# All expert pairs ahead of all split blocks, the first pair's weights fetched ahead, and the second block's token list made by TensorE

**Profiler page.** How to read it: one execution, slowest core, us unless ns; L and a number is a source line. 1 busy time by engine, 2 the same in 40 slices (tenths; PEclk the granted TensorE clock), 3 DMA queues, 4 the chain that set the end, 5 groups by cost and what they waited for, 6 DMA issues and landing times.

```text
span 2141.9 us, 25185 instructions
## 1 busy us (share of the span) xinstructions
PE 1901.3 (89%) x9480; PEld 1354.5 (63%) x9480; DVE 1155.8 (54%) x1197; ACT 834.1 (39%) x871; POOL 170.6 (8%) x161
## 2 busy tenths in 40 slices
PE   6999899999998999688878787787899999999981
PEld 6775688888888777574423222232568888888870
DVE  5965463232345755882201111100569999999985
ACT  5346353232243343361100000000357777777761
POOL 1010000000000030140000000000001111111102
PEclk9999999999999999599999999999999999999995
DMA  6468328322236332389999999999999999999965
GB/s 204 167 201 317 134 83 300 99 98 99 99 99 161 103 133 81 129 280 377 400 420 419 418 418 421 422 422 422 417 402 377 393 380 396 376 393 379 393 245 206
DMA packets 142662, 604.11 MB, mean 282 GB/s; under 512 B 18114, under 2 KB 19009, under 8 KB 111073
## 3 DMA queue, kind: packets, MB, share of 16 engines
q1 hardware_dynamic: 120928, 541.10, 65.4%
q0 software_dynamic: 12400, 42.65, 5.6%
q10 hardware_dynamic: 9264, 19.40, 2.7%
HBM read 564.15 MB, written 38.96 MB: 282 GB/s over the span
## 4 chain that ended last, share of the span: by engine, by line
PE 39%; DMA 18%; DVE 7%; issue 2%; ACT 2%; SPq 1%; POOL 0%; DVEq 0%; ACTq 0%; POOLq 0%
PE ps L2218 9%; PE ps L2220 9%; PE ps L2219 9%; DMA ring<-in_exp_w_gu 9%; PE ps L2714 8%; DMA scr<-in_exp_w_gu 4%; DMA ring<-in_exp_w_down 4%; DMA scr<-in_exp_w_down 1%; PE ps L2661 1%; PE ps L2653 1%; DVE split L1949 1%; SPq L648 1%; DVE scr L2171 1%; DVE actT L1949 1%; PE ps L2641 1%
## 5 line engine op out<-in xcount | busy, mean ns | idle before, releaser
L2714 PE MATMUL ps<-scr 128*64 128x512 f32 x1152 | 274.3, 621 | 66.8 <-DMA scr<-in_exp_w_gu 48.0
L2714 PEld LDWEIGHTS ps<-scr 128*64 128x64 f32 x1152 | 92.9, 142 | 237.4 <-issue 237.1
L1431 DVE TENSOR_TENSOR split<-ring,split 128x2048 fp32r<-128x2048 f32 x54 | 123.8, 2292 | 199.8 <-ACT split L932 199.4
L2067 DVE TENSOR_SCALAR scr<-ps 128x1024 f32<-128x1024 f32 x26 | 31.7, 1221 | 343.9 <-PE ps L2714 343.9
L2218 PE MATMUL ps<-split,spare 128*128 128x512 f32 x440 | 176.0, 400 | 12.9 <-DVE spare L2050 7.5
L2218 PE MATMUL ps<-actT,split 128*128 128x512 f32 (+1 forms) x480 | 174.6, 364 | 8.1 <-issue 6.0
L2714 PE MATMUL ps<-ring,scr 128*64 128x512 f32 x576 | 141.5, 635 | 45.2 <-DMA ring<-in_exp_w_gu 24.1
L932 ACT ACTIVATE split<-ring 128x2048 fp32r<-128x2048 f32 x54 | 103.2, 1912 | 200.4 <-PE ps L2220 189.6
L1949 DVE TENSOR_TENSOR split<-scr,split 128x2048 fp32r<-128x2048 f32 x68 | 154.6, 2293 | 46.7 <-ACT split L1224 46.7
L2218 PE MATMUL ps<-split,actT 128*128 128x512 f32 x448 | 176.9, 395 | 2.0 <-DVE scr L1908 1.5
L2219 PE MATMUL ps<-split,actT 128*128 128x512 f32 x448 | 175.6, 392 | 0.0
(11 more groups left out here) (481 smaller groups left out, 3592.0 us busy)
## 6 DMA issues: line engine op xcount, KB each, us to landing
scr<-in_exp_w_gu SPq DMA_DIRECT2D x192, 1024.0 KB, 9.5
ring<-in_exp_w_gu SPq DMA_DIRECT2D x88, 1024.0 KB, 9.2
scr<-in_exp_w_down SPq DMA_DIRECT2D x88, 1024.0 KB, 10.4
ring<-in_exp_w_down SPq DMA_DIRECT2D x52, 1024.0 KB, 9.7
plain<-in_ada_w SPq DMA_DIRECT2D x24, 1024.0 KB, 6.7
ring<-in_w_in SPq DMA_DIRECT2D x18, 1024.0 KB, 6.5
ring<-in_w_ff_in SPq DMA_DIRECT2D x16, 1024.0 KB, 5.3
ring<-in_w_ff_out SPq DMA_DIRECT2D x16, 1024.0 KB, 4.9
```

Of the source, the lines that this page charges most:

```text
L1431: tt(r32(part(n, 1)), piece(n % 2), part(n, 0), ALU.subtract).then_inc(S("split_ready"), 1)
L2067: ts(sw_g, ps[:, 0:2, :].rearrange("p n d -> p (n d)"), SWI_LIMIT, None, ALU.min).then_inc(S("sw_gate"), 1)
L2714: ins = mm(ps[half, bank, :], stat[:, half], w[h][:, x, :], start=first and x < 2, stop=True, skip_group_check=True)
```

**Starting point.**

| what | value |
|---|---|
| median of 3 runs | 2139.14 us |
| the profiled execution's own time | 2143.7 us |
| its span | 2141.9 us |
| granted clock of TensorE, mean | 0.955 |
| TensorE busy | 1901.3 us (89%) |
| VectorE busy | 1155.8 us (54%) |
| ScalarE busy | 834.1 us (39%) |
| read from HBM | 564.15 MB |

**Reference program.**

```python
def moe_ffn(h, router_w, router_b, w_gu, b_gu, w_down, b_down):
    logits = (xt @ router_w + router_b).astype(f32)
    top_val, top_idx = lax.top_k(logits, TOP_K)          # 4 of 32 experts for each token
    gate = jax.nn.softmax(top_val, axis=-1)
...
    def expert_block(args):
        xblk, e = args
        gu = xblk @ w_gu[e] + b_gu[e]
        g, up = gu[:, :D_FF_2], gu[:, D_FF_2:]
        g = jnp.minimum(g, SWIGLU_LIMIT)
        up = jnp.clip(up, -SWIGLU_LIMIT, SWIGLU_LIMIT)
        act = (up + 1.0) * (g * jax.nn.sigmoid(SWIGLU_ALPHA * g))
        return act @ w_down[e] + b_down[e]
```

**Modification.** Experts 0 and 1 now share pair block 0, with 64 rows each, and nine pairs and twelve split blocks follow; the blocks for rows over the limits stay last. Of block 0's 16 gate and up pieces, 8 go into a buffer of their own (`plain`, which held other weights earlier in the kernel) and 8 through the ring. The list of block 1 is made by 16 products that compare every token's slot numbers with the places of the block; it no longer depends on expert 1. Some small tiles take the place of tiles no longer used. The diff, cut to its core:

```diff
-
-SMALL = 18
-PAIRS = SMALL // 2
-LARGE = NE - 2 - SMALL
-RESUME = 2 + PAIRS
+EVEN = 9
+LARGE = NE - 2 - 2 * EVEN
+RESUME = 1 + EVEN
 FIXED = RESUME + LARGE
 MAX_EXTRA = 20
 MAX_BLOCKS = FIXED + MAX_EXTRA
...
         gsum, posf = view(15648, NT), view(15656, NT * TOPK)
+        posf_1 = view(15672, NT * TOPK)
         tok_f, in_first, slots_f = view(15704, NT), view(15712, NT, 2), view(15744, P)
+        may_first = view(15720, NT, 2)
...
-        first_idx = sb("first_idx", [P, 2], I32)
+        slot_idx = gla_g[:, 32:33].bitcast(I32)
+        first_idx = gla_g[:, 33:35].bitcast(I32)
+        takes_1 = (view(1024, 2 * NT, P), view(3072, 2 * NT, P))
...
+
+
+        OPENING, AHEAD = (0, 1, 2, 3, 8, 9, 14, 15), (4, 5, 6, 7, 10, 11, 12, 13)
+
+        def ahead(y):
+
+            n = AHEAD.index(y)
+            return plain[:, n * PIECE:(n + 1) * PIECE]
+
+
+
+
+        pairs_all = 16 + 24 * (RESUME - 1)
+        in_order = [("pair", n) for n in (*OPENING, *range(16, pairs_all))]
+        pair_end = len(in_order)
+        in_order += [("split", n) for n in range(8)] + [("pair", pairs_all + n) for n in range(8)]
+        in_order += [("split", n) for n in range(8, 20)]
...
+            if known(b, 0):
+                return opening_place(b, y) % RAW
             return (pair_start_of(b)[1] + y) % RAW
...
             sp.wait_ge(S("split_ready"), len(pieces))
-            for x in range(2):
-                load_part(0, x, 0)
+            def first_gates(some):
+
+                for y in some:
+                    if y in OPENING:
+                        load_gate(0, y, y % 2)
+                    else:
+                        sp.dma_start(ahead(y), a["exp_w_gu_2"][0, y % 2, y // 2 * P:(y // 2 + 1) * P, :])\
+                            .then_inc(S(f"x_ada_or_ahead_in{AHEAD.index(y) // 2}"), 16)
+
+            first_gates(range(2))
             full(sp, ("pm", 1, 1))
-            for x in range(2, 4):
-                load_part(0, x, 0)
+            first_gates(range(2, 4))
+            full(sp, ("wo", 2, NT - 1, 1))
+            first_gates(range(4, 8))
             full(sp, ("lg", NT - 1))
+            first_gates(range(10, 14))
             sp.wait_ge(S("xs_stored"), 16 * NT)
-            for x in range(4, 8):
-                load_part(0, x, 0)
-            for x in range(12):
-                load_part(1, x, 1 if x < 8 else 0, None if x < 8 else x - 8)
+            first_gates((8, 9, 14, 15))
             sp.wait_ge(S("blocks_known"), 1)
             n_blocks = FIXED + sp.value_load(blk_e[0:1, 63:64], min_val=0, max_val=MAX_EXTRA)
-            load_gates(2)
-            for x in range(4):
-                load_part(2, x, 1, x)
-            load_gates(3)
-            load_downs(2, 3, 16)
-            with sp.Fori(4, RESUME) as b:
+            load_gates(1)
+            load_downs(0, 1, 16)
+            with sp.Fori(2, RESUME) as b:
                 load_gates(b)
                 load_downs(b - 1, b, 16)
...
+                pool.wait_ge(S("first_lists"), b + 1)
                 if b:
                     pool.wait_ge(S("xgT_full"), b)
                 pool.indirect_dma_start(xg, None, xs_dram[:, :], bass.IndirectOffsetOnAxis(first_idx[:, b:b + 1], 0))\
@@ -863,20 +887,18 @@
...
             pool.wait_ge(S("xs_stored"), 16 * NT)
-            pool.wait_ge(S("first_lists"), 1)
             gather_first(0)
             choose_gate(0)
             pool.wait_ge(S("slots_known"), 1)
-            fill_slots(range(0, NT * TOPK // 2))
+            fill_slots(range(4))
             gather_first(1)
+            fill_slots(range(4, NT * TOPK))
+            pool.wait_ge(S("onehot"), 1)
             choose_gate(1)
-            fill_slots(range(NT * TOPK // 2, NT * TOPK))
             pool.wait_ge(S("slots_filled"), 16 * NT * TOPK)
-            pool.wait_ge(S("onehot"), 1)
-            loop_turn(1)
             pool.wait_ge(S("blocks_known"), 1)
             n_blocks = FIXED + pool.value_load(blk_e[0:1, 63:64], min_val=0, max_val=MAX_EXTRA)
-            with pool.Fori(2, n_blocks) as b:
+            with pool.Fori(1, n_blocks) as b:
                 loop_turn(b)
...
-            for x in range(2):
-                high_part(0, x)
             act.wait_ge(S("top_diff"), 1)
             af(gate[:], gate[:], ACT.Exp).then_inc(S("top_exp"), 1)
-            full(act, ("lg", NT - 1))
-            for x in range(2, 4):
-                high_part(0, x)
...
+            step(ts(may_first, rank[:, :, 0:2], float(HS), None, ALU.is_lt))
+            step(tt(may_first, may_first, mask[:, :, 0:2], ALU.mult))
+            step(stt(in_first, rank[:, :, 0:2], 1.0, may_first, ALU.add, ALU.mult))
+            step(stt(in_first[:, :, 1], may_first[:, :, 1], float(HS), in_first[:, :, 1], ALU.mult, ALU.add))
             step(ts(in_first, in_first, -1.0, None, ALU.add))
             for n in range(2):
                 ins = tt(takes[:, n], over(slots_f, 1, NT), over(in_first[:, :, n], 2, P), ALU.is_equal)
...
-            out_of("first", cp(first_idx[:], full(dve, "first")[:, 0:2]))
+            out_of("first", cp(first_idx[:, 0:1], full(dve, "first")[:, 0:1]))
             copied(dve, "first")
             dve.sem_inc(S("first_lists"), 1)
 
+            last = (HS, P - HS * LARGE)
+            step(ts(base, order, float(last[0]), float(last[1]), ALU.mult, ALU.add))
             step(ts(few, order, float(LARGE), None, ALU.is_lt))
+            step(stt(sort_key, order, float(P - last[0]), few, ALU.mult, ALU.mult))
+            step(tt(base, base, sort_key, ALU.add))
+            step(stt(base, few, float(RESUME * P - last[1]), base, ALU.mult, ALU.add))
             step(ts(cap, few, float(HS), float(HS), ALU.mult, ALU.add))
-            step(nc.vector.memset(cap[:, 0:2], float(P)))
-            step(ts(base, order, float(HS), float(RESUME * P - 2 * P + HS * LARGE), ALU.mult, ALU.add))
-            step(tt(base, base, few, ALU.mult))
-            step(ts(few, order, float(HS), float(2 * P - HS * LARGE), ALU.mult, ALU.add))
-            step(tt(base, base, few, ALU.add))
-            step(ts(base[:, 0:2], e_f[:, 0:2], float(P), None, ALU.mult))
+            step(nc.vector.memset(cap[:, 0:2], float(HS)))
+            step(ts(base[:, 0:2], e_f[:, 0:2], float(HS), None, ALU.mult))
...
+            step(ts(posf_1, posf, float(-P), None, ALU.add))
+            for h in range(2):
+                ins = tt(takes_1[h], over(slots_f, 1, 2 * NT), over(posf_1[:, 2 * NT * h:2 * NT * (h + 1)], 2, P), ALU.is_equal)
+            ins.then_inc(S("takes"), 1)
...
-            loop_turn(0)
-            loop_turn(1)
-            pair_turn(2)
-            with dve.Fori(3, RESUME - 1) as b:
+            input_copy(0)
+            dve.wait_ge(S("second_list"), 1)
+            cp(first_idx[:, 1:2], ps[:, 4, 0:1]).then_inc(S("first_lists"), 1)
+            block_lists()
+            pair_turn(0)
+            with dve.Fori(1, RESUME - 1) as b:
                 pair_turn(b)
             pair_turn(RESUME - 1)
...
             for n in range(2):
                 for i in range(NT):
-                    ins = mm(bank[:, n:n + 1], takes[:, n, i, :], tok_f[:, i:i + 1], start=(i == 0), stop=(i == NT - 1))
+                    ins = mm(bank[:, 0:1], takes[:, n, i, :], tok_f[:, i:i + 1], start=(n + i == 0), stop=((n, i) == (1, NT - 1)))
             done("first", ins)
...
+            def second_list():
+
+
+                pe.wait_ge(S("takes"), 2)
+                for n in range(NT * TOPK):
+                    ins = mm(ps[:, 4, 0:1], takes_1[n // 8][:, n % 8, :], tok_f[:, n // TOPK:n // TOPK + 1],
+                             start=(n == 0), stop=(n == NT * TOPK - 1))
+                ins.then_inc(S("second_list"), 1)
+
             def pair_product(b, y, places, first=False):
 
 
-                for h in range(2):
-                    pe.wait_ge(S(f"raw_in{pair_slot(b, y + h)}"), 16 * pair_loads(b, y + h))
-                w = [raw(pair_slot(b, y + h)).rearrange("p (k d) -> p k d", d=HALF) for h in range(2)]
+                if known(b, 0) and y in AHEAD:
+                    pe.wait_ge(S(f"x_ada_or_ahead_in{AHEAD.index(y) // 2}"), 16 * (1 + NADA * KD // 4 + 2))
+                    w = [ahead(y + h) for h in range(2)]
+                else:
+                    for h in range(2):
+                        pe.wait_ge(S(f"raw_in{pair_slot(b, y + h)}"), 16 * pair_loads(b, y + h))
+                    w = [raw(pair_slot(b, y + h)) for h in range(2)]
+                w = [x.rearrange("p (k d) -> p k d", d=HALF) for x in w]
+                parts_of = ((0, HS, 0), (HS, P, 1))
                 for x, (stat, bank) in enumerate(places):
-                    for h in range(2):
-                        half = slice(HS * h, HS * (h + 1))
-                        ins = mm(ps[half, bank, :], stat[:, half], w[h][:, x, :],
+                    for at, end, h in parts_of:
+                        ins = mm(ps[at:end, bank, :], stat[:, at:end], w[h][:, x, :],
```

(144 more changed lines are left out.)

36 lines of the change are left out of this document (13 added, 23 removed).

**Outcome.** The edit saved 0.55% of the run time.

The changed kernel takes 2128.96 us (median of 5 runs, 2124.77 to 2133.47) against 2139.23 us before: a ratio of 0.9945 with a 95% interval of 0.9928 to 0.9962. A second set of runs on one chip gave 2128.31 against 2142.37 us, 0.9934 (0.9916 to 0.9953). That is faster, as forecast, and inside the range of 2092 to 2144 us, but the gain is 10 to 14 us and not 34. The profiled execution took 2133.47 us (span 2131.8 us).

The account below looks back on a forecast made before the run. Transfers were taken to bound the pairs and TensorE the split blocks. The 46th piece landing near 1013 us instead of 1049.6 gains some 35 us, kept to the end with no spill: 2105 us, range 2092 to 2144.

Parts of the forecast that it names:

- all steady stages: Expert phase: pairs bound by transfers at 421 GB/s, about 62 us each; split blocks bound by TensorE, 35 us each.
- the opening: Start of the expert phase: pair 0 starts near 915 us, where before the first pair started at 978 us.
- the gain of the opening: Some 35 us won at the start of the expert phase, kept by transfers through nine saturated pairs.
- the baseline of the sum: Expert weights before the change: the 46th piece lands about 1049.6 us, to compare with 1013 us after.
- full transfers from the end of pair 0's gates: From near 945 us, with 20 pieces in, 26 more at 2.6 us each; the 46th lands near 1013 us.
- The new list work: Ahead of pair 0: vector and list work of a few us, mostly hidden; 16 small products take about 4 us.
- 14 pieces instead of 6: Fetch in 800 to 900 us, where DMA is only 0.22 and 0.42 busy: 14 pieces instead of 6.
- The risk that was priced: Experts 0 and 1 over 64 rows: one spill 35 us, about 2138 us; two about 2173; slower had chance 0.23.

**Why the direction was right and the gain a third of the forecast.**

The prediction said that all steady stages stay as they are, that the opening comes sooner, and that the gain of the opening is kept to the end. All three hold. Times below are counted from the router's rank product, the product just ahead of the expert phase that numbers the tokens of each expert, since one execution can be microseconds late before it gets there. The pair stage runs at 417 to 422 GB/s and the split stage at 462 to 467 matmuls in 100 us in both kernels. The 50th piece of expert weights lands 15.7 us sooner (161.4 us behind the rank product before, 145.7 us after), and the last expert product 19 to 20 us sooner (1204.3 against 1184.0 and 1184.9 us in two traces). The lead holds through the pairs, 15 to 18 us at the first VectorE operation of each block from the third to the last pair, and grows to 20.3 and 19.2 us over the first three split blocks (first and second trace after); then it stays. The kernel as a whole became 10.3 us faster in one set of runs and 14.1 us in another, not 34.

**The main cause of the measured gain, and of its size, is when pair 1, the second block, may start.** In the changed kernel TensorE reaches pair 1 65 to 66 us behind the rank product, with 22 pieces in or on their way (16 of pair 0 and a full ring of 6), and within 8 us of it transfers are full and stay so. That moment is set by a chain of TensorE and VectorE: 26.7 us to pair 0's first product, 30.2 us of its 16 gate and up pieces, 9.2 us of hand-over (VectorE's work on the results and on the next rows, and the turning of the hidden rows). With the making of block 1's token list taken out of that chain (6.1 us of products and 2.6 us of comparisons), pair 1 started 10.7 us sooner than in one trace of the changed kernel and 9.2 us sooner than in the other, the last expert product came 9.8 and 10.7 us sooner, and the kernel took 2119.5 us in place of 2128.3. Before, TensorE came to its 21st piece 89.8 us behind the rank product (977.97 less 888.13 us), behind two split blocks whose pieces cost it three products each. That one block of undivided pieces in place of those two makes the gain is read from the two chains; no run took that part of the change alone.

**The step that failed: the baseline of the sum.** The prediction compared a 46th piece that lands at 1049.6 us before with one at 1013 us after. The transfer it read is the 50th: 8 pieces of block 0, 12 in block 1's turn, 16 of the first pair, 4 of block 1 and 10 of the second pair. Four pieces at the 2.6 us that each takes while transfers are full (in the traces the pairs of 24 pieces follow each other in 62.1 to 62.7 us) are 10.4 us of the 35 that never were there. That was a miscount in the order of the loads, no property of the chip.

**The second step that failed: full transfers from the end of pair 0's gates.** The start and the end of those gates were foreseen at about 915 and 945 us; less the 9.5 us by which that trace ran late ahead of the router, they came at 914.9 and 945.1 us. But the prediction let transfers run at full rate from 945 us on, with 20 pieces in. The ring had room for two more, and the next slot came free only behind pair 1's first products, at 967.5 us in that trace (958 us with the same 9.5 taken off). By the prediction's own rate the 50th piece was due 135 us behind the rank product; it came at 145.7, so this term is 10.7 us. Together the two steps take 21 us from the 36.6 that the two readings gave (the prediction rounded them to 35) and leave 15.5: the 15.7 us seen at the 50th piece. That the kernel's own gain is near it too, 14.1 us in one set of runs, is partly luck: it is made of the 19 to 20 us at the last expert product less what the first layers give back. In the two profiled executions the spans differ by 10.1 us, 20.3 behind the rank product less 9.5 ahead of it and 0.7 behind the last expert product.

**The new list work does not hide.** The prediction called it "a few us" that "mostly hides", though its start of pair 0 near 915 us already had the list's products in it, at about 4 us. They took 6.1 and 5.5 us in the two traces, the comparisons ahead of them 2.6 us, and without both the kernel is 8.8 us faster. So the list costs nearly as much as the smaller of the two measured gains, 10.3 us.

**Fetching ahead was not what helped.** The prediction put the gain down to "14 pieces instead of 6" in the stretch where transfers were idle. With the 8 pieces of the extra buffer asked for later, four of them by 24.5 us and four by about 3 us, the kernel took 2127.6 us against 2128.3 us. TensorE's chain covers that fetch wholly. No run took the extra buffer away, so this speaks of when the pieces are asked for, and not of the room that they have.

**Nor were the scatters of token numbers the loss.** GpSimd writes 16 of them into a table in DRAM while pair 0 runs, and the DMA share stood at 0.98 and 1.01 with 230 and 259 GB/s moved. With 12 of 16 left out the share fell to 0.69 and 0.50 and the kernel took 2127.9 us, the same. And moving the idle time did not remove it: with block 0's eight down pieces in the extra buffer transfers ran at 325 and 423 GB/s in 940 to 960 us, around the hand-over, and fell to 177 and 207 GB/s in 1010 to 1030 us, and the kernel took 2130.2 us; with the 12 scatters also left out, 2124.5 us.

**The risk that was priced and did not come.** Experts 0 and 1 hold no more than 64 rows each: 25 blocks ran (1 + 9 + 12 + 3) for 26. The prediction gave a spill 35 us, and nothing here tests that price.

**What stays open.** Seven traces of the changed kernel and its variants, whose first layers are the same as before but for four small comparisons and the places of small tiles, have the rank product 0.4 to 9.5 us behind that of the one trace before (888.1 us). Most of the spread goes with the granted clock in 240 to 280 us: 0.83 where it is 9.5 us late, 0.92 and 0.91 where it is 4.9 and 3.3, and 0.97 to 0.99 where it is 0.9 or less; but 0.95 stands both in the trace before and in one that is 3.5 us late. The Trainium skill (TensorE: Matmul & The Clock Gate, What's actually happening) says of the start of a kernel that how many products run at the lower clock changes from one run of it to the next. The traces show the like further in, 0.76 to 0.93 in 200 to 240 us of eight executions of the same layers.

Whether the change makes such dips likelier can't be told with a single trace of the kernel before. An estimate from the spans of the runs points that way. If the part behind the rank product takes as long in every execution as in the trace, 1253.8 us before and 1234.2 or 1235.1 us after, the median spans of 2140.7 us (19 executions) and 2126.9 us (11) put the rank product near 887 us before and at 892 to 893 us after. That would give back 5 to 6 of the 19 to 20 us and leave the 14.1 us measured; no run shows the cause. Nor is it known why the lead grows by 2 to 3.5 us from the last pair to the third split block.

**What to carry to other kernels.**

When a stream that is full of transfers is started sooner, ask for two numbers: how many pieces are in when the consumer begins to free slots steadily, and what sets that moment. Here the gain was the difference of those, not the idle time of the DMA ahead of it; asking earlier for pieces that are in anyway when the consumer starts was worth nothing, and extra room for the pieces behind them mostly moved the standstill to where that room was emptied. When two kernels are compared at "the n-th piece", count both from the order of issue and tie both to a common event, since an execution can run microseconds late before it reaches the change.

**What the runs showed of the hardware.**

- A full DMA share does not mean that bytes move: while scatters of single token numbers ran, the share was 0.98 and 1.01 at 230 and 259 GB/s, and without most of them 0.69 at 261 GB/s. Where loads were waiting, the same share moved 213 GB/s beside the scatters and 378 GB/s without most of them (1.07 and 0.94 in 930 to 940 us). The Trainium skill (DMA: Bandwidth & Descriptors, Specifications) asks for at least 512 B in a transfer for full rate; the scatters write 4 B for each token, and the traces agree. The reason given there, a read-modify-write for smaller ones, is shown by no run here.
- The same layers were granted a clock of 0.76, 0.83, 0.84, 0.86 and 0.90 in 200 to 240 us of different executions of the changed kernel and its variants, and the router's rank product moved from 888.5 to 897.6 us.
- Sixteen products with one moving column each and a full load of weights took 6.1, 5.5 and 3.7 us in three traces. Where they took 6.1 us (918 to 924 us) the granted clock was 0.67 in 910 to 920 us and 0.53 in the next 10; where they took 3.7 us (911 to 914 us) it was 0.82 in 910 to 920 us.
